# The last chunk of a causal depthwise convolution: diagonal matmuls, VectorE and GpSimd taps replaced by four-lane packs on TensorE

## The chip, the cores and the metric

The kernel runs on 1 core of one Trainium2 chip. The metric is device time in microseconds (us) of one execution. The kernel before took 991.63 us (median of 3 runs, 990.32 to 992.38).

## The reference, cut to what matters

One decoder layer on 576 tokens (512 of a prompt, 8 sequences of 8 sample tokens): a SwiGLU feed-forward part, a token mixer, a second feed-forward part, each behind an RMSNorm with modulation. The mixer's convolution half, on 512 channels:

```
u_conv = a * sigmoid(g)                       # a, g: column blocks of hm @ w_in
conv_ext = concatenate([conv_prev, u_conv])   # 30 earlier positions in front
v = depthwise_causal_conv(conv_ext, w_dw) + b_dw     # 31 taps, per channel
v = silu(layernorm(v, ln_g, ln_b))            # over the 512 channels
mix = concatenate([v, p]) @ w_out             # p: the pooling half
```

## The kernel before, in words

Channels lie on the 128 partitions and tokens along the row, so the convolution's 512 channels are 4 chunks of 128. `conv_p` holds a chunk's 542 prompt positions, `conv_s` its 304 sample positions; a tap k is the window that starts at k, times a weight per channel. Large products are made in two parts each operand (a rounded high part and a low part), three passes a product.

The mixer section of TensorE's program: six units of w_in (`unit`, whose tiles are `tile_a` and `tile_b`), the pooling half's four products (`pool_product`), the taps of the last chunk that are on TensorE (`conv_batch`), the column sums of the LayerNorm (`ln_sum`, ones times `v`), three quarters of a modulation product (`ada_products(6, 0, 3)`), and the first unit of w_out by chunks (`out_chunk(0)` to `(7)`), with the sum of squares (`token_sums`) and the spreading of 1/std (`spread`) between them. `out_chunk(4)` to `(7)` need the normalised `v`.

The taps: VectorE does chunks 0, 1 and 2 one after the other, in PSUM, two instructions a tap (prompt and sample), each waiting for the tap before; the last 3 or 4 taps of each chunk are scaled by ScalarE into `tap_raw` (`scaled_window`) and added by GpSimd (`add_taps`). Of the last chunk (3) VectorE does 9 taps (`last_seeds`, from `glu(3)` on), ScalarE with GpSimd 8, and TensorE 14: for each tap ScalarE makes a 128x128 diagonal of the weights (`diagonal`) and `conv_batch` multiplies it with the window in float32 into `tile_a`. `add_seeds` on GpSimd and two adds on VectorE (L2295, L2296) join the three sums; their semaphore `pe_taps_added` releases `ln_sum(3)`. From `ln_sum_done` VectorE subtracts the mean (`ln_centred`), ScalarE squares, VectorE adds the squares, TensorE sums them (`ln_var_mm`), and so on to `vmix_hi_ready` and `vmix_lo_ready`, for which `out_chunk(4)` waits.

SyncE's queue (L553 on) is in order: the state outputs (L589 to L592) are issued as soon as the last unit of w_in has been read (`tile_read`), then two loads of w_ada (numbers 27 and 28, each waiting until TensorE has used the load three before it), then units of w_out. The order in every queue is written out by hand.

Of the kernel before, what the change touches and what calls it, by code (L numbers as in the profile page):

```python
# [31 lines left out]
P = 128  # L32
# [148 lines left out]
DIAGONALS = 5  # L181
LAST = CONV_CHUNKS - 1
SEED_TAPS = 9
POOL_TAPS = (3, 4, 4, 8)
FIRST_POOL_TAP = tuple(WIDTH - n for n in POOL_TAPS[:LAST]) + (SEED_TAPS,)
ADDED_TAPS = [(c, k) for c in range(CONV_CHUNKS)
              for k in range(FIRST_POOL_TAP[c] + 1, FIRST_POOL_TAP[c] + POOL_TAPS[c])]
PE_TAP0 = SEED_TAPS + POOL_TAPS[LAST]
PE_TAPS = WIDTH - PE_TAP0

# [25 lines left out]
V_ALL = V_COND + KD * ROWS  # L216


def trunk(nc, x_in, w_units, w_ada, w_pool, vectors, conv_state, pool_state,
          y_out, conv_p_out, pool_p_out, conv_s_out, pool_s_out):  # L220
    ctx = ExitStack()
    with ctx:
# [3 lines left out]
        def sem(name):  # L226
            return ctx.enter_context(nc.semaphore(name))
# [37 lines left out]
        last_taps = x_hi_room[:, 1, X_FREE:X_FREE + TOKENS]  # L265
# [49 lines left out]
        def pool_sum(c):  # L315
            return last_taps if c == LAST else v[:, c, :]
# [7 lines left out]
        seed_prompt_ps = tile_b[:, 1, 0:SEQ]  # L324
        seed_sample_ps = ada_ps[:, 1, DEC_BATCH * DEC_SEQ:2 * DEC_BATCH * DEC_SEQ]
# [4 lines left out]
        def ada_slot(a):  # L330
# [57 lines left out]
        seed_tap, tap_begun, tap_scaled, pool_tap, seeds_added = (  # L388
            sem("seed_tap"), sem("tap_begun"), sem("tap_scaled"), sem("pool_tap"), sem("seeds_added"))
# [6 lines left out]
        diag_ready, diag_used, pe_taps_added = sem("diag_ready"), sem("diag_used"), sem("pe_taps_added")  # L396
# [157 lines left out]
        def _(sp):  # L554
# [33 lines left out]
            sp.wait_ge(tile_read[1], plain(OUT))  # L588
            sp.dma_start(conv_p_out, conv_p[:, :, SEQ:]).then_inc(state_out, 16)  # L589
# [27 lines left out]
        def _(pe):  # L617
# [402 lines left out]
            keep_warm(0, 74)  # L1020
# [35 lines left out]
            def conv_batch(b):  # L1056

                if b == 0:
                    pe.wait_ge(tile_read[1], plain(OUT))
                    pe.wait_ge(tile_read[0], plain(OUT))  # L1060
                for kk in range(min(DIAGONALS, PE_TAPS - b * DIAGONALS)):
                    k = PE_TAP0 + b * DIAGONALS + kk
                    pe.wait_ge(diag_ready, b * DIAGONALS + kk + 1)
                    pe.matmul(tile_a[:, 0, 0:SEQ], diag[:, kk, :], conv_p[:, LAST, k:k + SEQ],
                              start=(k == PE_TAP0), stop=(k == WIDTH - 1))
                    mm = pe.matmul(tile_a[:, 1, 0:DEC_BATCH * DEC_SEQ], diag[:, kk, :],
                                   conv_s[:, LAST, DEC_BATCH * k:DEC_BATCH * (k + DEC_SEQ)],
                                   start=(k == PE_TAP0), stop=(k == WIDTH - 1))
                    mm.then_inc(diag_used, 1)
# [31 lines left out]
            out_chunk(1)  # L1101
            pe.wait_ge(ln_sq_added, CONV_CHUNKS - 1)
# [5 lines left out]
            ada_products(6, 3)  # L1108
# [16 lines left out]
        def _(act):  # L1125
# [377 lines left out]
            nc.scalar.activation(cond[:, 0:KD * ROWS], vec[:, V_COND:V_ALL],  # L1503
# [77 lines left out]
            def diagonal(n):  # L1581

                if n < DIAGONALS:
                    act.wait_ge(ident_ready, 1)
                else:
                    act.wait_ge(diag_used, n - DIAGONALS + 1)
                w = V_WDW + LAST * WIDTH + PE_TAP0 + n
                nc.scalar.activation(diag[:, n % DIAGONALS, :], ident[:], ACT.Copy, scale=col(w)).then_inc(diag_ready, 1)

            def diagonals(b):  # L1590

                for n in range(DIAGONALS * b, min(DIAGONALS * (b + 1), PE_TAPS)):
                    diagonal(n)
# [1088 lines left out]
```

## Time and profile before

| | |
|---|---|
| median of 3 runs | 991.63 us (990.32 to 992.38) |
| the profiled execution | 991.29 us |
| its span, first to last instruction | 989.5 us |
| outside the span | 1.8 us |
| granted TensorE clock, mean | 0.996 |
| TensorE matmul busy | 974.2 us (98%) |
| VectorE busy | 671.2 us (68%) |
| ScalarE busy | 544.4 us (55%) |
| GpSimd busy | 618.8 us (63%) |

The profile is read from the whole to the stretch: the busy shares say which engine has no room, the chain of waits says which work follows on which, and the timelines of one engine show in what order and at what pitch its instructions start. A duration in a timeline is from start to end, and matmuls overlap, so the cost of a matmul is the distance between two starts. A float32 matmul has two records. The mixer runs from 428 to 554 us of the span and the stretch of the change from 511 to 546 us.

### The profile page before, as it was taken

How to read it: one execution, taken by the hardware profiler on the slowest of the kernel's cores; microseconds unless marked ns; L12 is line 12 of the kernel's file. 1: busy time of each engine (PE TensorE's matmuls, PEld its weight loads, DVE VectorE, ACT ScalarE, POOL GpSimd, SP SyncE). 2: the span in 40 equal slices, each digit the busy share in tenths (PEclk: the TensorE clock that was granted, in tenths of full speed). 3: DMA queues.
4: the chain of work that ended last, by engine and by line, in shares of the span. 5: the costliest groups of instructions: out<-in, count | busy, mean ns of one | idle time of the engine just before them, and what ended most of it. 6: DMA issues, size and time to landing. Idle time of an engine off the chain costs nothing.

```text
span 989.5 us, 20106 instructions
## 1 busy us (share of the span) xinstructions
PE 974.2 (98%) x7567; PEld 937.3 (95%) x7567; DVE 671.2 (68%) x1386; ACT 544.4 (55%) x1015; POOL 618.8 (63%) x535
## 2 busy tenths in 40 slices
PE   9999999999999999999999999999999999999997
PEld 7799999999999998889986898999999999999996
DVE  3777666677666654459996347967666776667676
ACT  5756554566555552364484337665545665545663
POOL 3257766667766564346997133676766776766773
PEclk9999999999999999999999999999999999999998
DMA  9922322223223427746223821223222322223222
GB/s 357 380 90 85 118 94 89 86 94 122 85 86 138 150 97 260 266 159 250 71 50 159 307 73 60 85 94 121 85 86 87 115 99 86 86 89 125 86 86 97
DMA packets 22718, 127.53 MB, mean 129 GB/s; under 512 B 4192, under 2 KB 7392, under 8 KB 8032
## 3 DMA queue, kind: packets, MB, share of 16 engines
q1 hardware_dynamic: 19744, 105.28, 29.8%
q10 hardware_dynamic: 2880, 20.97, 5.6%
q8 instruction: 61, 1.00, 0.4%
q14 instruction: 33, 0.27, 0.1%
HBM read 123.06 MB, written 3.19 MB: 128 GB/s over the span
## 4 chain that ended last, share of the span: by engine, by line
PE 87%; POOL 6%; DVE 2%; DMA 2%; issue 2%; ACT 1%; DVEq 0%; SPq 0%; POOLq 0%; ACTq 0%
PE tile_a L822 23%; PE tile_b L822 23%; PE ada_ps L822 18%; PE tile_a L657 6%; PE tile_b L657 5%; PE tile_a L795 2%; PE ada_ps L633 2%; PE tile_b L795 2%; POOL w_lo L2335 1%; PE tile_b L678 1%; DMA ada_lo<-w_ada 1%; POOL x_hi_room L2533 1%; POOL sums L2488 1%; PE stat_ps L919 1%; POOL v L2533 1%
## 5 line engine op out<-in xcount | busy, mean ns | idle before, releaser
L2377 POOL TENSOR_TENSOR w_lo<-w_raw,w_hi 128x512 fp32r<-128x512 f32 (+1 forms) x177 | 225.5, 1282 | 92.8 <-ACT w_hi L1175 92.8
L2377 POOL TENSOR_TENSOR w_lo<-s_raw,w_hi 128x512 fp32r<-128x512 f32 (+1 forms) x118 | 152.5, 1294 | 74.7 <-ACT w_hi L1175 74.5
L1175 ACT ACTIVATE w_hi<-w_raw 128x512 fp32r<-128x512 f32 (+1 forms) x177 | 109.4, 619 | 65.3 <-PE ada_ps L822 52.6
L822 PE MATMUL tile_a<-x_hi,w_hi 128*128 128x288 f32 x400 | 117.8, 295 | 0.1
L822 PE MATMUL tile_b<-x_hi,w_hi 128*128 128x288 f32 x400 | 117.7, 294 | 0.0
L822 PE MATMUL tile_a<-x_hi,w_lo 128*128 128x288 f32 x400 | 117.7, 294 | 0.0
L822 PE MATMUL tile_b<-x_hi,w_lo 128*128 128x288 f32 x400 | 117.7, 294 | 0.0
L822 PE MATMUL tile_a<-x_lo,w_hi 128*128 128x288 f32 x400 | 117.6, 294 | 0.0
L822 PE MATMUL tile_b<-x_lo,w_hi 128*128 128x288 f32 x400 | 117.6, 294 | 0.0
L2335 POOL TENSOR_TENSOR w_lo<-w_raw,w_hi 128x2048 fp32r<-128x2048 f32 x13 | 59.8, 4603 | 71.6 <-ACT w_hi L1151 67.7
L822 PE MATMUL ada_ps<-x_hi,w_hi 128*128 128x288 f32 x320 | 94.2, 294 | 0.0
L822 PE MATMUL ada_ps<-x_hi,w_lo 128*128 128x288 f32 x320 | 94.1, 294 | 0.0
L822 PE MATMUL ada_ps<-x_lo,w_hi 128*128 128x288 f32 x320 | 94.1, 294 | 0.0
L2415 POOL TENSOR_TENSOR h_lo<-sq,h_hi 128x288 fp32r<-128x288 f32 x76 | 62.3, 838 | 45.6 <-ACT h_hi L1250 45.6
L822 PEld LDWEIGHTS tile_a<-x_hi,w_hi 128*128 128x128 f32 x400 | 75.1, 188 | 0.3 <-issue 0.3
L822 PEld LDWEIGHTS tile_b<-x_hi,w_lo 128*128 128x128 f32 x400 | 75.1, 188 | 0.0
L822 PEld LDWEIGHTS tile_a<-x_hi,w_lo 128*128 128x128 f32 x400 | 75.1, 188 | 0.0
L822 PEld LDWEIGHTS tile_b<-x_hi,w_hi 128*128 128x128 f32 x400 | 75.1, 188 | 0.0
L822 PEld LDWEIGHTS tile_a<-x_lo,w_hi 128*128 128x128 f32 x400 | 75.1, 188 | 0.0
L822 PEld LDWEIGHTS tile_b<-x_lo,w_hi 128*128 128x128 f32 x400 | 75.1, 188 | 0.0
L1175 ACT ACTIVATE w_hi<-s_raw 128x512 fp32r<-128x512 f32 (+1 forms) x118 | 73.0, 619 | 0.9 <-PE tile_a L822 0.8
L1175 ACT ACTIVATE w_hi<-stat_ps 128x512 fp32r<-128x512 f32 (+1 forms) x118 | 63.8, 588 | 12.0 <-PE tile_a L822 6.2
(352 smaller groups left out, 2970.7 us busy)
## 6 DMA issues: line engine op xcount, KB each, us to landing
w_raw<-w_units SPq DMA_DIRECT2D x78, 1024.0 KB, 4.9
ada_lo<-w_ada SPq DMA_DIRECT2D x16, 1024.0 KB, 7.7
ada_lo<-w_ada ACTq DMA_DIRECT2D x14, 1024.0 KB, 7.5
ada_hi<-w_ada ACTq DMA_DIRECT2D x6, 1024.0 KB, 6.3
x<-x_in SPq DMA_DIRECT2D x4, 576.0 KB, 5.5
y_out<-x SPq DMA_DIRECT2D x8, 288.0 KB, 2.5
x_lo_room<-conv_state SPq DMA_DIRECT2D x1, 480.0 KB, 11.1
conv_s_out<-x_lo_room SPq DMA_DIRECT2D x1, 480.0 KB, 4.7
```

The costliest lines, as they stand in the source:

```text
L633: mm = pe.matmul(ada_bank(s)[32 * g:32 * g + 32, 0:ADA_N], cond_of(k), ada_slot(a)[:, kk, ADA_N * g:ADA_N * (g + 1)], start=(k == 0), stop ...
L657: mm = pe.matmul(ps[:, h, 0:HALF], w_block(w, w_slot, block_col), r(k, h), start=(first and n == 0), stop=(last and n == 2))
L678: mm = pe.matmul(tile_b[:, h, 0:HALF], w_block(w, u % 2, block(1, k)), t(k, h), start=(k == 0 and i == 0), stop=(k == kc - 1 and i == 2))
L795: mm = pe.matmul(tiles[t][:, h, 0:HALF], w_block(w, u % 2, up_block(t, k)), r(k, h), start=(k == 0 and n == 0), stop=(k == KD - 1 and n == 2))
L822: mm = pe.matmul(ps, slot(w, i)[:, P * k:P * (k + 1)], r, start=(first and n == 0 and k == 0), stop=(n == 2 and k == kc - 1), skip_group_c ...
L919: mm = pe.matmul(out[:, j:j + 1], part[:, begin:begin + P], ones[:, 0:1], start=(first and j == 0), stop=(last and j == TOKEN_BLOCKS - 1))
L1175: nc.scalar.activation(slot(w_hi, i, wide(u)), source, ACT.Copy).then_inc(ready, 1)
L2335: nc.gpsimd.tensor_tensor(w_unit(w_lo, side), raw_unit(side), w_unit(w_hi, side).bitcast(F32), ALU.subtract).then_inc(w_lo_ready, 1)
L2377: return nc.gpsimd.tensor_tensor(slot(w_lo, i, n), raw, slot(w_hi, i, n).bitcast(F32), ALU.subtract)
L2415: nc.gpsimd.tensor_tensor(h_slot(h_lo, kk, x_slot), t1_raw[:, n - 1, :], h_slot(h_hi, kk, x_slot).bitcast(F32), ALU.subtract).then_inc(ht_ ...
L2488: nc.gpsimd.tensor_tensor(dst_p[:, first:POOL_P], src_p[:, first:POOL_P], src_p[:, first - d:POOL_P - d], ALU.add)
L2533: nc.gpsimd.tensor_tensor(t, t, tap_raw[:, n % 2, :], ALU.add).then_inc(pool_tap, 1)
```

## The change

TensorE takes all 31 taps of the last chunk. Three of them (28 to 30) stay diagonals. The other 28 are 7 packs of 4 taps: 32 channels (a group g) are copied four times, each copy shifted by one position, onto the 4 x 32 partitions of `shifted_p(g)` and `shifted_s(g)`; a 128x32 matrix `pack(q, g)` has the weights of taps 4q to 4q+3 on four stacked diagonals; one matmul of 128 rows and 32 columns then adds four taps of 32 channels. Four such matmuls, one a group, write the four partition quarters of `tile_a`. The copies are 32 DMAs on SyncE's queue (16 of 32x536 numbers, 16 of 32x256), ahead of the state outputs. GpSimd makes the packs with four instructions (`make_packs`) after `add_taps(0, 2)`. Gone are `last_seeds`, `add_seeds`, the last chunk's 8 taps of ScalarE and GpSimd and 11 of the 14 diagonals. Chunk 2 gets one tap more on VectorE and one less on GpSimd. In TensorE's order, `ln_sum(0)` and `ln_sum(1)` stand ahead of the packs, `ada_products(6, 3)` moves from behind `out_chunk(3)` to ahead of `token_sums`, and the 74 warming transposes at the kernel's start become 54 and three times 6, each six behind a wait for one of the sums of squares.

```diff
-DIAGONALS = 5
+DIAGONALS = 3
 LAST = CONV_CHUNKS - 1
-SEED_TAPS = 9
-POOL_TAPS = (3, 4, 4, 8)
+POOL_TAPS = (3, 4, 3)
...
+COPIES = 4
+LANES = P // COPIES
+PACKS = 7
+PE_TAP0 = COPIES * PACKS
+PACK_P = SEQ + COPIES * (PACKS - 1)
+PACK_S = DEC_BATCH * (DEC_SEQ + COPIES * (PACKS - 1))
...
             sp.wait_ge(tile_read[1], plain(OUT))
+            sp.wait_ge(pooled_ready, GROUPS)
+            sp.wait_ge(pool_tap, len(ADDED_TAPS))
+            for g in range(COPIES):
+                lanes = slice(LANES * g, LANES * (g + 1))
+                for j in range(COPIES):
+                    copy = slice(LANES * j, LANES * (j + 1))
+                    sp.dma_start(shifted_p(g)[copy, :], conv_p[lanes, LAST, j:j + PACK_P]).then_inc(shifted_in, 16)
+                    sp.dma_start(shifted_s(g)[copy, :],
+                                 conv_s[lanes, LAST, DEC_BATCH * j:DEC_BATCH * j + PACK_S]).then_inc(shifted_in, 16)
             sp.dma_start(conv_p_out, conv_p[:, :, SEQ:]).then_inc(state_out, 16)
...
-            keep_warm(0, 74)
+            keep_warm(0, 54)
+            for added in range(4, KD - 1):
+                pe.wait_ge(sq_used, added)
+                keep_warm(0, 6)
             column_sums(0)
...
+            def conv_packs():
+
+                pe.wait_ge(packs_ready, 2)
+                pe.wait_ge(shifted_in, 16 * 2 * COPIES * COPIES)
+                for q in range(PACKS):
+                    first = COPIES * q
+                    for g in range(COPIES):
+                        pe.matmul(tile_a[LANES * g:LANES * (g + 1), 0, 0:SEQ], pack(q, g),
+                                  shifted_p(g)[:, first:first + SEQ], start=False, stop=(q == PACKS - 1))
+                    for g in range(COPIES):
+                        mm = pe.matmul(tile_a[LANES * g:LANES * (g + 1), 1, 0:DEC_BATCH * DEC_SEQ], pack(q, g),
+                                       shifted_s(g)[:, DEC_BATCH * first:DEC_BATCH * (first + DEC_SEQ)],
+                                       start=False, stop=(q == PACKS - 1))
+                mm.then_inc(conv_packed, 1)
...
-            conv_batch(0)
+            conv_diagonals(0, 2)
             pool_product(3)
-            for b in range(1, -(-PE_TAPS // DIAGONALS)):
-                conv_batch(b)
+            conv_diagonals(2, DIAGONALS)
             pe.wait_ge(pmix_full, GROUPS)
-            for c in range(CONV_CHUNKS - 1):
-                ln_sum(c)
+            ln_sum(0)
+            ln_sum(1)
+            conv_packs()
+            ln_sum(2)
             ln_sum(CONV_CHUNKS - 1).then_inc(ln_sum_done, 1)
             ada_products(6, 0, 3)
...
             out_chunk(1)
+            ada_products(6, 3)
             pe.wait_ge(ln_sq_added, CONV_CHUNKS - 1)
...
             out_chunk(3)
-            ada_products(6, 3)
             ada_products(7, 0, 1)
...
-            conv_unrolled(2, 1, 16)
+            conv_unrolled(2, 1, 15)
             glu(3)
-            last_seeds()
-            conv_end(2, 16)
-
-            dve.wait_ge(diag_used, PE_TAPS)
-            dve.wait_ge(seeds_added, 1)
-            vc, t = by_half(v[:, LAST, :]), by_half(last_taps)
-            nc.vector.tensor_tensor(prompt(vc), prompt(t), split2(tile_a[:, 0, 0:SEQ]), ALU.add).then_inc(pe_taps_added, 1)
...
+            conv_end(2, 15)
+
+            dve.wait_ge(conv_packed, 1)
+            vc = by_half(v[:, LAST, :])
+            nc.vector.tensor_scalar(prompt(vc), split2(tile_a[:, 0, 0:SEQ]), col(V_BDW + LAST), None,
+                                    ALU.add).then_inc(pe_taps_added, 1)
...
+            def make_packs():
+
+                nc.gpsimd.tensor_tensor(split2(lane_pairs), split2(ident[:, 0:P // 2]), split2(ident[:, P // 2:]),
+                                        ALU.add).then_inc(lane_step, 1)
+                pool.wait_ge(lane_step, 1)
+                nc.gpsimd.tensor_tensor(lane, lane_pairs[:, 0:LANES], lane_pairs[:, LANES:], ALU.add).then_inc(lane_step, 1)
+                pool.wait_ge(lane_step, 2)
+                for row, first, last in ((packs_row1, 0, 4), (packs_row3, 4, PACKS)):
+                    n = COPIES * (last - first)
+                    nc.gpsimd.tensor_tensor(row.rearrange("p (a m) -> p a m", m=LANES),
+                                            lane.unsqueeze(1).broadcast_to([P, n, LANES]),
+                                            col(V_PACK + COPIES * first, n).unsqueeze(2).broadcast_to([P, n, LANES]),
+                                            ALU.mult).then_inc(packs_ready, 1)
```

## Rows read from the trace of the kernel before

**Rows 1.** The page: busy time of the engines, and the chain by engine.

```profile
PE 974.2 (98%) x7567; PEld 937.3 (95%) x7567; DVE 671.2 (68%) x1386; ACT 544.4 (55%) x1015; POOL 618.8 (63%) x535
...
PE 87%; POOL 6%; DVE 2%; DMA 2%; issue 2%; ACT 1%; DVEq 0%; SPq 0%; POOLq 0%; ACTq 0%
```

**Rows 2.** The stretch of the taps: us, then PE, PEld, DVE, ACT, POOL busy, PEclk, DMA share, GB/s.

```profile
511.20:528.30 17.10, 16.45 (x63) 9.46 (x63) 17.06 (x41) 14.55 (x31) 16.02 (x13) 1.00 0.27 49
```

**Rows 3.** Timeline of PE, 509 to 547 us: start, duration, engine, line, operation.

```profile
509.60 0.42 PE L657 MATMUL tile_b<-x_hi,w_lo 128*128 128x288 f32 x2
...
511.29 1.13 PE L1064 MATMUL tile_a<-conv_p,x_hi_room 128*128 128x512 f32 x2 [0.47 <-DVE x_lo_room L2218]
...
516.72 0.78 PE L981 MATMUL stat_ps<-x_lo,wp_hi 128*128 128x288 f32 x4
...
518.62 1.08 PE L1064 MATMUL tile_a<-conv_p,x_hi_room 128*128 128x512 f32 x2
...
519.71 1.08 PE L1064 MATMUL tile_a<-conv_p,x_hi_room 128*128 128x512 f32 x2
...
528.26 4.10 PE L1078 MATMUL stat_ps<-v,ones 128*128 128x288 f32 x16
532.29 2.80 PE L633 MATMUL ada_ps<-ada_lo,cond 128*32 128x256 f32 x48
...
539.05 1.28 PE L919 MATMUL stat_ps<-ones,mean_ab 128*128 128x1 f32 x10 [0.60 <-DVE mean_ab L2310]
...
546.24 0.53 PE L795 MATMUL tile_a<-x_hi,w_hi 128*128 128x288 f32 x2
```

**Rows 4.** Timeline of DVE: the gate of chunk 3, one tap's pitch, the joining add.

```profile
510.43 0.68 DVE L2216 TENSOR_TENSOR conv_p<-sil,tile_b 128x512 f32<-128x512 f32 x1
...
519.04 0.74 DVE L2240 SCALAR_TENSOR_TENSOR ada_ps<-conv_p,vec,ada_ps 128x512 f32<-128x512 f32 x1
...
519.89 0.74 DVE L2240 SCALAR_TENSOR_TENSOR ada_ps<-conv_p,vec,ada_ps 128x512 f32<-128x512 f32 x1
...
529.40 0.69 DVE L2295 TENSOR_TENSOR v<-x_hi_room,tile_a 128x512 f32<-128x512 f32 x1 [0.19 <-POOL x_hi_room L2539]
```

**Rows 5.** Timeline of POOL: the idle time after `add_taps(0, 2)`, the last tap of chunk 2 kept, two low parts.

```profile
460.50 4.63 POOL L2335 TENSOR_TENSOR w_lo<-w_raw,w_hi 128x2048 fp32r<-128x2048 f32 x1 [4.06 <-ACT w_hi L1151]
...
508.70 1.45 POOL L2533 TENSOR_TENSOR v<-v,tap_raw 128x576 f32<-128x576 f32 x1
...
512.84 2.81 POOL L2523 TENSOR_TENSOR x_lo<-full,x_hi 128x576 fp32r<-128x576 f32 x2
```

**Rows 6.** Timeline of SP: the first two of the four state outputs, issued back to back.

```profile
511.32 0.62 SPq L589 DMA_DIRECT2D conv_p_out<-conv_p  x1
511.99 0.63 SPq L590 DMA_DIRECT2D conv_s_out<-x_lo_room  x1
```

**Rows 7.** Issues of w_ada and of x_in on SP: ns min/median/max.

```profile
L561 SPq DMA_DIRECT2D ada_lo<-w_ada x16: 327/328/511, 3.1 to 545.5; - x16
...
L557 SPq DMA_DIRECT2D x<-x_in x4: 412/432/452, 1.2 to 2.6; - x4
```

**Rows 8.** From issue to landing, us: y_out, pool_s_out, and w_ada number 27 (issued 533.4).

```profile
y_out<-x SPq DMA_DIRECT2D x8, 288.0 KB, 2.5
...
pool_s_out<-x_hi_room SPq DMA_DIRECT2D x1, 240.0 KB, 5.3
...
ada_lo<-w_ada SPq DMA_DIRECT2D x1, 1024.0 KB, 5.0
```

**Rows 9.** A stretch at the kernel's end, PE idle (columns as in Rows 2).

```profile
984.00:986.00 2.00, 0.00 (x0) 0.00 (x0) 0.88 (x3) 0.00 (x0) 0.84 (x2) 0.50 0.83 296
```

**Rows 10.** Timeline of the kernel's start: warming transposes, squares added, first sums.

```profile
2.15 10.24 PE L989 MATMUL tile_a<-ident 128*128 128x128 f32 x74 [2.15 <-POOL ident L2452]
...
8.19 4.21 DVE L1739 TENSOR_TENSOR mean_ab<-mean_ab,sq 128x576 f32<-128x576 f32 x5 [0.81 <-ACT sq L1280]
...
12.55 1.25 PE L919 MATMUL stat_ps<-ones,mean_ab 128*128 128x1 f32 x10 [0.16 <-DVE mean_ab L1739]
```

More of the change, by code:

```diff
@@ L180 @@
 POOL_S = (POOL_PAD + DEC_SEQ) * DEC_BATCH
[L181 removed]
+DIAGONALS = 3
 LAST = CONV_CHUNKS - 1
[L183 to L186 removed]
+POOL_TAPS = (3, 4, 3)
+FIRST_POOL_TAP = tuple(WIDTH - n for n in POOL_TAPS)
+ADDED_TAPS = [(c, k) for c in range(LAST)
               for k in range(FIRST_POOL_TAP[c] + 1, FIRST_POOL_TAP[c] + POOL_TAPS[c])]
[L188 to L189 removed]
+COPIES = 4
[4 more added lines that the diff above has]
+PACK_S = DEC_BATCH * (DEC_SEQ + COPIES * (PACKS - 1))
 def added_before(c):
@@ L313, in trunk, with shifted_p, shifted_s, pack @@
         acc_ps = stat_ps[:, :, 0:HALF]
-        def pool_sum(c):
-            return last_taps if c == LAST else v[:, c, :]
+        def shifted_p(g):
+            room = (sums if g < 2 else tap_raw).rearrange("p a n -> p (a n)")
+            return room[:, g % 2 * PACK_P:(g % 2 + 1) * PACK_P]
+        def shifted_s(g):
+            return sq.rearrange("p a n -> p (a n)")[:, g * PACK_S:(g + 1) * PACK_S]
+        def pack(q, g):
+            row, n = (packs_row1, q) if q < 4 else (packs_row3, q - 4)
+            return row[:, n * P + g * LANES:n * P + (g + 1) * LANES]
         def sample_ps(c):
@@ L1054, in _, with conv_diagonals @@
             pool_product(2)
-            def conv_batch(b):
-                if b == 0:
+            def conv_diagonals(first, last):
+                if first == 0:
                     pe.wait_ge(tile_read[1], plain(OUT))
                     pe.wait_ge(tile_read[0], plain(OUT))
[L1061 to L1069, printed above, removed]
+                for n in range(first, last):
+                    k = PE_TAP0 + n
+                    pe.wait_ge(diag_ready, n + 1)
+                    pe.matmul(tile_a[:, 0, 0:SEQ], diag[:, n, :], conv_p[:, LAST, k:k + SEQ], start=(n == 0), stop=False)
+                    pe.matmul(tile_a[:, 1, 0:DEC_BATCH * DEC_SEQ], diag[:, n, :],
+                              conv_s[:, LAST, DEC_BATCH * k:DEC_BATCH * (k + DEC_SEQ)], start=(n == 0), stop=False)
+            def conv_packs():
[11 more added lines that the diff above has]
+                mm.then_inc(conv_packed, 1)
             def ln_sum(c):
@@ L1579, in pmix_round, with diagonals @@
                 nc.scalar.activation(at_plain(x_hi, g), by_half(full[:, g % 2, :]), ACT.Copy).then_inc(pmix_hi_ready, 1)
[L1581 to L1593, printed above, removed]
+            def diagonals():
+                act.wait_ge(ident_ready, 1)
+                for n in range(DIAGONALS):
+                    w = V_WDW + LAST * WIDTH + PE_TAP0 + n
+                    nc.scalar.activation(diag[:, n, :], ident[:], ACT.Copy, scale=col(w)).then_inc(diag_ready, 1)
             def scaled_window(out, c, k, done):
@@ L1624, in _ @@
             glu_gate(1)
-            diagonals(0)
+            diagonals()
             pool_scale(0)
@@ L1648, in _ @@
             pmix_read(1)
-            tap_scale(7, 8)
             pool_round(3)
```

63 lines of the change are left out of this document (18 added, 45 removed).

## The prediction

> **What bounds the kernel now.** I read the busy shares first: TensorE is busy 98% of the span, and the chain of waits lies on it for 87% [rows 1]. So the time is TensorE's program plus its waits, and the question is when `out_chunk(4)` starts, the first work behind the change that the change doesn't move; from there the two programs are alike. Second, the stretch of the taps: 17.1 us with TensorE, VectorE and GpSimd all busy for 16 to 17 us, at full clock [rows 2]. Four engines share the last chunk and finish together. Third, TensorE's timeline [rows 3]: taps from 511.29 to 528.26, the four `ln_sum` to 532.29, `ada_products(6, 0, 3)`, a wait of 0.60 us for the squares at 539.05, and `out_chunk(4)` at 546.24. What the new kernel must beat is 546.24.
>
> **The change, part by part.**
>
> *The gate.* All of chunk 3 waits for `glu(3)`. VectorE ran it at 510.43, straight behind its taps [rows 4], while the tile it reads was done at 509.60 + 0.42 = 510.02 [rows 3]. One tap less stands ahead of it (0.85 us, the distance from 519.04 to 519.89 [rows 4]), so it moves forward by 0.4 us, and TensorE and SyncE start at 510.9 instead of 511.3. GpSimd's last tap, for which the copies also wait, ends at 508.70 + 1.45 = 510.15 [rows 5] and sets nothing.
>
> *The copies.* 32 DMAs now stand on SyncE's queue. The trace has no DMA from SBUF to SBUF and none of 32 rows, so I bound it. The pitch of issues: `conv_p_out` to `conv_s_out`, 512 runs each, is 0.67 us, of which 0.62 is the issue and 0.05 a gap [rows 6]; loads with 256 runs (x_in) take 0.43 and with 128 runs (w_ada) 0.33 at the least [rows 7]. The upper end is 0.67. A straight line through the three sizes gives 0.26 for 32 runs, with the gap 0.31; below that, down to 0.1, nothing in the rows points, but nothing shows that a fixed part of 0.2 us exists for so small a copy either. I take 0.36, between the line and the smallest row with its gap (0.38), since 128 runs is the nearest size. From the last issue to landing: 2.5 us, as y_out, the quickest in these rows; 5.3 is the upper end (pool_s_out, behind three others) [rows 8]. The copies are there at 510.9 + 31 x 0.36 + 2.5 = **524.6**.
>
> The Trainium skill speaks against this way of copying: DMA: Bandwidth & Descriptors, section Rules for kernel authors, asks to join small transfers into one, since under 64 KB mostly overhead is paid; here are 16 of 69 KB and 16 of 33 KB. Its fixed cost of about 2.0 us a DMA in place of my 2.5 would bring the copies 0.5 us earlier; y_out's 2.5 for 288 KB agrees roughly. Four outputs issued within 2.7 us landed within 5.3 each, so here the fixed costs overlap, and it is the issuing that adds up.
>
> *TensorE until the copies are there.* Three tap pairs at 1.09 (518.62 to 519.71), `pool_product(3)` 0.9, and a wait of some 0.6 for its evacuation (GpSimd's two low parts, 2.81 us, start 1.4 us earlier than at 512.84 because a tap ahead of them is gone [rows 5]): 515.7. Then `ln_sum(0)` and `(1)`, half of the 4.03 us from 528.26 to 532.29 [rows 3]: 517.8. From there TensorE has nothing to do until 524.6, for nearly 7 us. Everything later needs either the copies or `tile_a`. This is the step on which the forecast rests.
>
> *The packs.* `ada_products` has the same form, 128 rows by 32 columns in four partition quarters: 48 records in 2.80 us are 6 groups of four, 0.45 us a group of 256 columns [rows 3]. One such float32 product alone would take 0.43 at full clock, so the four run side by side. 512 columns cost 0.9; the 64 sample columns between 0.1 (a quarter of 0.45) and 0.45 (if the eight records set the pace), I take 0.28. Seven packs: 7 x 1.18 = 8.3 us, ends 7.0 and 9.5. Against that, the 14 diagonals with their waits took 17.0 us.
>
> *Behind the packs.* `ln_sum(2)` covers VectorE's bias add (0.9 us, like the add at 529.40 [rows 4]); chunk 2 itself is done at about 522.5, since 9 taps less and one more leave 8 x 0.85 of the 529.2 away. `ln_sum(2)` and `(3)` are 2.05 us, then the path from 532.29 to 546.24 is the old one, 13.95 us, less the wait of 0.60: GpSimd's low part of the w_out unit, which held the squares back, now ends before 522, 13 us early. Sum: copies + 8.3 + 2.05 + 13.35 = copies + 23.7, so **548.3**, against 546.24: **2.1 us later**. The break-even is copies at 522.5.
>
> *The moved `ada_products(6, 3)`.* It needs load 27, issued when the first quarter is used (1.1 us behind 532.29, at 533.4) and landing 5.0 later [rows 8], so 6.1 us behind the start of `ada_products(6, 0, 3)`. TensorE comes to it after 2.7 + 3.4 = 6.1. Price 0, up to 1 us if the load is slower. It puts the sum of squares 0.9 us later on TensorE; the squares are ready before it, and the normalised `v` comes about when `out_chunk(4)` does: 0 to 0.5, taken as 0. The load's queue is free again at 510.9 + 32 x 0.36 + 2.7 (four outputs) = 525.1, long before; with pitches of 0.67 at 535, still about in time.
>
> *The clock.* In all stretches of the taps the granted clock is 1.00 (2.4 GHz) [rows 2]; at the kernel's end, where TensorE stops, it is 0.50 (1.2 GHz) [rows 9]. So a gap of 7 us should bring it down before the packs. How long it stays down once work resumes no row shows: 0 us lost if it returns at once, 8.3 if all seven packs run at half of it. I take 2.0, a quarter, as half clock for two packs: the new work is dense. Half-clocked work afterwards would be more. The skill's TensorE: Matmul & The Clock Gate, Part 1, agrees in kind: it calls the throttled state the default, released by activity.
>
> *With one answer.* `make_packs`: 992 elements a row in four instructions, at 1.45 us for 576 some 2.5 to 3 us, in 4.06 us of idle time before 460.50 [rows 5]; twice that would delay a low part for which TensorE has no wait in this trace. ScalarE's and GpSimd's removed taps: nothing, neither is late afterwards. The start: 54 transposes at 0.138 end at 9.6, then three times 0.83 against sums 0.84 apart, ending at the same 12.4, where TensorE waited 0.16 anyway [rows 10]: 0, at most 0.3.
>
> **Sum.** 991.3 (the profiled execution; 0.3 below the median of 991.6, which is less than the runs' spread) + 2.1 + 2.0 = **995.4 us**.
>
> **The rivals.** A difference of 0.2%, 2.0 us, is about what a measurement of this kernel can tell from none.
>
> *The copies come early (faster).* Place: SyncE's queue. If a copy of 32 runs is issued in 0.15 us, the copies land at 518.0, TensorE hardly waits and keeps its clock; the end is 518 + 23.7 = 541.7, or 4.5 us earlier: 986.8. It decides for faster from a pitch of 0.30 downwards (with the clock kept), and clearly from 0.24. For it: issue times fall with the number of runs [rows 7]. Against it: from 256 to 128 runs they fall by only 0.1 us.
>
> *The clock holds or comes back at once.* The same waiting, without the 2.0: 993.4, and 991.8 with the pitch of 0.31. This is inside, or on the edge of, no difference. For it: the recovery is not in the trace. Against it: rows 9.
>
> *The copies are slower.* At the 0.67 of the state outputs they land at 534.2, 11.7 us behind the old end with everything behind them: 1005. For it: it is the pitch of the only writes from these tensors. Against it: these have sixteen times the runs.
>
> *The packs don't run side by side.* Then 28 pairs at 1.09 replace 8.3 us: 22 more, 1017. The `ada_products` rows speak plainly against it. That the change does not do what it says (packs that add other taps or leave some out) would not alter the time of the instructions, which is all the sum uses.
>
> **How the numbers follow.** The forecast case (copies between 523 and 528, clock lost in part) 0.56, own range 993 to 1000; clock kept 0.17; early copies 0.13; slow copies 0.10; packs in series 0.02; the rest 0.02. Within the forecast case a small part ends below 2 us. So faster 0.13, same 0.20, slower 0.67. The range takes in pitches to 0.47 and half the packs at half clock above, 1001.5, and most of the early case below, 988.5; outside are the slow copies and the best of the early ones.
>
> **What would show it.** Right: 32 issues on SyncE 0.3 to 0.4 us apart; TensorE idle from about 518 to 524 or 525, waiting for a DMA; granted clock 0.50 in that gap and shortly after; a pack 1.2 us at full clock; `out_chunk(4)` 2 to 5 us later. Wrong: an issue pitch under 0.25 or over 0.5, a gap shorter than 4 us, a clock of 1.00 throughout, packs of 2 us or more at full clock, or a new wait behind `out_chunk(1)` for load 27.

## The result, and the profile after

The kernel after takes 1003.71 us (median of 5 runs, 1002.14 to 1006.75), the kernel before 992.26 us (5 runs, 990.32 to 992.38) in the same comparison: a ratio of 1.0119 with a 95% interval of 1.0105 to 1.0134. It is slower by 1.2%, where 0.4% was forecast, and lies 2.2 us above the range. The profiled execution is the 1006.75 one, the slowest of the five; its span is 1004.7 us and its mean granted clock 0.986.

The page, as in [rows 1]. TensorE is busy for 2 us more, and its share fell: of the 15.2 us that were added to the span, 13 are idle TensorE.

```profile
PE 976.3 (97%) x7633; PEld 936.7 (93%) x7633; DVE 664.3 (66%) x1370; ACT 533.7 (53%) x986; POOL 608.1 (61%) x530
```

TensorE's timeline, which answers to [rows 3]:

```profile
514.04 1.13 PE L1090 MATMUL tile_a<-conv_p,x_hi_room 128*128 128x512 f32 x2 [0.18 <-DVE x_lo_room L2238]
...
518.88 2.18 PE L1116 MATMUL stat_ps<-v,ones 128*128 128x288 f32 x8
536.37 1.07 PE L1101 MATMUL tile_a<-sums,x_hi_room 128*32 128x512 f32 x2 [15.31 <-DMA sq<-x_lo_room]
...
538.26 1.09 PE L1101 MATMUL tile_a<-sums,x_hi_room 128*32 128x512 f32 x2
...
543.10 0.61 PE L1101 MATMUL tile_a<-sums,x_hi_room 128*32 128x512 f32 x2
...
544.07 0.61 PE L1101 MATMUL tile_a<-sums,x_hi_room 128*32 128x512 f32 x2
...
546.13 2.37 PE L1116 MATMUL stat_ps<-v,ones 128*128 128x288 f32 x8
548.43 2.80 PE L656 MATMUL ada_ps<-ada_lo,cond 128*32 128x256 f32 x48
...
554.53 1.07 PE L656 MATMUL ada_ps<-ada_lo,cond 128*32 128x256 f32 x16
555.53 1.28 PE L942 MATMUL stat_ps<-ones,mean_ab 128*128 128x1 f32 x10
...
561.87 0.54 PE L818 MATMUL tile_a<-x_hi,w_hi 128*128 128x288 f32 x2
```

TensorE waits 15.31 us for the last copy. A pack takes 1.9 us at first (from 536.37 to 538.26) and 0.97 at the end (543.10 to 544.07). `out_chunk(4)` starts at 561.87 where it started at 546.24.

The granted clock over that stretch (columns as in [rows 2]): 1.00 until 525, 0.50 through the rest of the wait and through the first packs, 1.00 again from 542.

```profile
523.00:525.00 2.00, 0.00 (x0) 0.00 (x0) 2.00 (x7) 0.00 (x0) 1.89 (x2) 1.00 0.37 92
525.00:530.00 5.00, 0.00 (x0) 0.00 (x0) 0.78 (x3) 0.00 (x0) 0.00 (x0) 0.51 0.31 78
530.00:536.30 6.30, 0.00 (x0) 0.00 (x0) 0.00 (x0) 0.00 (x0) 0.00 (x0) 0.50 0.28 71
536.30:542.00 5.70, 5.63 (x45) 1.89 (x49) 0.00 (x0) 0.00 (x0) 0.00 (x0) 0.50 0.73 148
542.00:546.20 4.20, 4.20 (x77) 1.75 (x69) 0.00 (x0) 0.00 (x0) 0.00 (x0) 0.98 0.00 0
```

SyncE's queue: the first copies, one from the middle and the last, which answer to [rows 6].

```profile
514.07 0.63 SPq L609 DMA_DIRECT2D sums<-conv_p  x1
514.74 0.59 SPq L610 DMA_DIRECT2D sq<-x_lo_room  x1
515.38 0.59 SPq L609 DMA_DIRECT2D sums<-conv_p  x1
...
524.24 0.59 SPq L609 DMA_DIRECT2D tap_raw<-conv_p  x1
...
534.36 0.58 SPq L610 DMA_DIRECT2D sq<-x_lo_room  x1
```

From 514.07 to 534.36 there are 31 distances of 0.65 us on average, 0.59 of it the issue (the time for which one DMA instruction holds the queue). A copy of 32 runs costs the queue what a state output of 512 runs costs. Meanwhile 71 to 92 GB/s are moved with the DMA engines busy for 0.28 to 0.37 (the rows above): they have room, the issuing has none. The last copy lands 2.0 us behind its issue (536.37 less 534.36).

### The profile page after: what moved, and what is told of

It is laid out like the page before. It is cut to its first block, busy times and chain, and to the rows that moved or that the text cites. A ratio compares the mean times of both kernels' runs of the same rounds, so it can differ in the third digit from the quotient of the medians.

```text
span 1004.7 us, 20215 instructions
## 1 busy us (share of the span) xinstructions
PE 976.3 (97%) x7633; PEld 936.7 (93%) x7633; DVE 664.3 (66%) x1370; ACT 533.7 (53%) x986; POOL 608.1 (61%) x530
## 4 chain that ended last, share of the span: by engine, by line
PE 95%; SPq 2%; DVE 1%; ACT 1%; issue 0%; POOL 0%; DMA 0%; DVEq 0%; POOLq 0%; ACTq 0%
PE tile_a L845 23%; PE tile_b L845 23%; PE ada_ps L845 18%; PE tile_a L680 8%; PE tile_b L680 7%; PE tile_a L818 3%; PE ada_ps L656 3%; PE tile_b L818 2%; PE tile_a L1012 1%; PE tile_b L701 1%; SPq L609 1%; PE ada_ps L1024 1%; SPq L610 1%; PE tile_a L1101 1%; PE stat_ps L942 1%; PE tile_a L730 1%
```

## The experiments

Each kernel was run beside the kernel before; "before" is its median on the same chip in the same comparison. All kernels made from the one after have the 74 warming transposes in one piece. "The gate" is the start of TensorE's first diagonal, the first work that waits for `glu(3)`. Every trace is of one execution.

**1. The split of the warming put back.** In the profiled execution the gate comes 3.1 us later than the sum had it (514.04 against 510.9), and this is there before the change's stretch begins: from 16 to 23 us the clock is down. The split was the suspect.

```diff
-            keep_warm(0, 54)
-            for added in range(4, KD - 1):
-                pe.wait_ge(sq_used, added)
-                keep_warm(0, 6)
+            keep_warm(0, 74)
```

> The changed kernel with the 74 warming transposes in one piece again. In the profile of the changed kernel the granted clock fell to 0.50 from about 17 to 23 us, and everything behind it runs 3.1 us late; the kernel before shows 1.00 there. Theory A: the split warming, with its two waits of 0.2 us, brings the clock down, in some executions. Then the clock is 1.00 in the first 40 us, SyncE's copies start at 511.0 instead of 514.1, and the median goes from 1003.7 to about 1001, with a smaller spread. Rival: the fall is chance and has nothing to do with the split; then the median stays within 1 us of 1003.7.

Measured: 1004.04 us (1003.11 to 1004.31), before 992.0, ratio 1.0126 (1.0111 to 1.0142). Nothing is won, and the clock at the start falls all the same (0.50 from 16 to 18 us). The wait for the copies is 15.27 us, the packs take 8.55. The split is not the cause.

**2. The split alone, in the kernel before.**

```diff
-            keep_warm(0, 74)
+            keep_warm(0, 54)
+            for added in range(4, KD - 1):
+                pe.wait_ge(sq_used, added)
+                keep_warm(0, 6)
```

> The kernel before with only the warming of the change (54 transposes and three times 6 behind waits). Theory A (the split brings the clock down): slower than before by up to 3 us in some executions, so a median of 992 to 995.5 and a spread of about 3 us; in the profile, if it is such an execution, a clock of 0.50 between 16 and 24 us. Rival (chance): no difference, 991 to 993, clock 1.00.

Measured: 991.8 us (990.91 to 992.77), ratio 0.9999 (0.999 to 1.0008). The split costs nothing; experiments 1 and 2 agree.

**3. No copies.** The packs read the unshifted `conv_p` and `conv_s` in place, with the same shapes; the copies and the wait for them are left out.

```diff
-                pe.wait_ge(shifted_in, 16 * 2 * COPIES * COPIES)
...
-                                  shifted_p(g)[:, first:first + SEQ], start=False, stop=(q == PACKS - 1))
+                                  conv_p[:, LAST, first:first + SEQ], start=False, stop=(q == PACKS - 1))
```

> The changed kernel with 74 transposes in one piece and without the 32 copies and the wait for them: the packs read the unshifted windows, so four taps in one pack all see the first one's window. Same packs, same matmuls. Theory: the copies' issuing is all that the change loses by. TensorE then has no gap: 4.8 us from the gate at 511.0, two column sums 2.05, seven packs at full clock 7 x 0.97 = 6.8, two column sums and the join 2.3, then the old path 13.3, so out_chunk(4) at about 540.3, 5.9 us ahead of the kernel before: 986 to 987. Rival: the packs or the moved products have a price of their own that the gap hides (chunk 2 on VectorE late, load 27 late): then 989 or more.

Measured: 987.0 us (986.21 to 988.66), before 992.0, ratio 0.9957 (0.9942 to 0.9973). TensorE's timeline of this kernel:

```profile
515.99 2.18 PE L1105 MATMUL stat_ps<-v,ones 128*128 128x288 f32 x8
518.10 1.07 PE L1090 MATMUL tile_a<-conv_p,x_hi_room 128*32 128x512 f32 x8
...
519.10 1.04 PE L1090 MATMUL tile_a<-conv_p,x_hi_room 128*32 128x512 f32 x8
...
525.03 2.37 PE L1105 MATMUL stat_ps<-v,ones 128*128 128x288 f32 x8
```

The packs follow `ln_sum(1)` without a gap and take 6.93 us, 0.97 to 1.00 each. So the arithmetic of the change is worth 5 us, and the copies cost it 17.

**4. The sample copies on ScalarE's queue**, behind `pmix_round(3)`, the prompt copies on SyncE's as before.

```diff
-                    sp.dma_start(shifted_s(g)[copy, :],
+                    act.dma_start(shifted_s(g)[copy, :],
```

> The changed kernel with 74 transposes in one piece and the 16 sample copies issued from ScalarE's queue (behind its last evacuation of the pooling half, at about 516.5) instead of SyncE's. Theory: the time to issue, 0.63 us a copy on one queue, sets when the copies are there. SyncE's 16 end at about 523, ScalarE's 16 at 516.5 + 16 x 0.63 + 2 = 528.5, 5 us ahead of the changed kernel's 533.3; the clock is still lost, so about 1001 - 5 = 996. Rival: the moving of the data (32 rows to 32 rows) sets it; then two queues bring nothing, 1000 to 1001, and the issues on both queues grow to about 1.2 us.

Measured: 1001.64 us (999.63 to 1002.73), ratio 1.0094 (1.0078 to 1.0111). SyncE's half is out by 523.1 (10.2 us after its start), but ScalarE comes to its own 4.8 us after the gate, and takes 0.72 us for each on average (0.62 is the median, one took 1.49):

```profile
517.71 11.59 ACTq L1688 DMA_DIRECT2D sq<-x_lo_room  x16
```

The packs start 19.3 us after the gate in place of 22.2: 3 us, where the theory had 5. SyncE's pitch did not grow (0.64), so the rival's reason does not hold. Half of the issues elsewhere is a help only as far as the other queue is free, and its pitch is no shorter.

**5. The gap filled**, to see what the clock alone costs: 126 transposes into `tile_b` between `ln_sum(1)` and the packs.

```diff
             ln_sum(1)
+            keep_warm(1, 126)
             conv_packs()
```

> The kernel after, with the 74 warming transposes in one piece and 126 further transposes into the idle tile_b between ln_sum(1) and the packs, so that TensorE is busy while the copies come; nothing else changes. Theory: the gap costs twice, once as waiting and once in the clock. The seven packs then take 7 x 0.97 = 6.8 us in place of 9.8 (in the 74-transpose kernel 8.4), so the time falls by 1.6 to 3 us, and the clock at the packs reads 1.00. If what lowers the clock at 16 to 23 us has to do with the gap's clock, the start reads 1.00 as well and 1 to 3 us more go: 998 to 1001. Rival: the clock at the packs is not decided by TensorE's own idling; then 1004 as before. The copies themselves stay where they are, so nothing under 997.

Measured: 1003.51 us (1001.8 to 1005.52), ratio 1.0112 (1.0091 to 1.0133), against 1.0126 of experiment 1, which is no difference. TensorE in this kernel, and then its granted clock:

```profile
519.37 13.92 PE L1012 MATMUL tile_b<-ident 128*128 128x128 f32 x126
535.40 0.62 PE L1098 MATMUL tile_a<-sums,x_hi_room 128*32 128x512 f32 x2 [2.12 <-DMA sq<-x_lo_room]
```

```profile
533.30:535.40 2.10, 0.00 (x0) 0.03 (x1) 0.00 (x0) 0.00 (x0) 0.00 (x0) 1.00 0.27 66
535.40:536.30 0.90, 0.90 (x8) 0.32 (x12) 0.00 (x0) 0.00 (x0) 0.00 (x0) 0.93 0.66 156
536.30:539.90 3.60, 3.60 (x37) 1.50 (x33) 0.00 (x0) 0.00 (x0) 0.00 (x0) 0.54 1.03 191
539.90:544.00 4.10, 4.10 (x76) 1.84 (x68) 0.00 (x0) 0.00 (x0) 0.00 (x0) 1.00 0.02 4
```

The clock stayed at 1.00 under the transposes. They were too few by 2 us, and the clock fell at 536.3, when TensorE had idled 2.12 us and was already back at work; two packs ran at half of it, and the packs took 8.62 us. So this run does not show the packs at full clock behind a filled gap, and what full filling would bring was not measured; neither theory nor rival is settled. That the waiting itself is the larger part follows from other traces: the packs took 9.76 us in the kernel after and 6.93 in kernel 3, so the clock accounts for about 3 of the 17 us.

**6. What an issue costs, by itself.** The kernel before with ten probe DMAs on SyncE's queue, ahead of the state outputs.

```diff
+            probes = [
+                (room[32:64, 0:536], conv_p[0:32, LAST, 1:537]),
+                (room[64:96, 0:536], conv_p[64:96, LAST, 0:536]),
+                (room[96:128, 0:512], conv_p[0:32, LAST, 0:512]),
+                (room[0:32, 1080:1088], conv_p[32:64, LAST, 0:8]),
+                (room[32:64, 1080:1088], conv_p[64:96, LAST, 0:8]),
+                (room[:, 540:1076], conv_p[:, LAST, 0:536]),
+                (room[0:32, 0:536], w_units[0][0:32, 0:536]),
...
```

> The kernel before, with ten probe DMAs on SyncE's queue behind the last pooled sum, from and to SBUF unless said otherwise, in this order: 32 rows of 536 to shifted partitions; 32 rows of 536 to the same partitions; 32 rows of 512; 32 rows of 8 shifted by 32 partitions, twice; 128 rows of 536; 32 rows of 536 from HBM; 32 rows of 256, twice; 128 rows of 64. What is read is the time from one issue to the next. Theory A: one issue costs about 0.6 us whatever its rows, bytes or partitions, because both ends are in SBUF and so each has to be described per row: then the 32-row ones from HBM are shorter (0.33), the 128-row ones longer. Theory B: a fixed 0.6 us for any DMA at this place: all ten within 0.55 to 0.65, the one from HBM too. Theory C: rows set it: 128 rows near 2 us, 32 near 0.6. The time of the kernel rises by up to 6 us or not at all, which is not the question here.

Measured (993.34 us, one run, before 992.53): the queue's issue durations by tile, ns min/median/max, with the first and last start.

```profile
L604 SPq DMA_DIRECT2D sums<-conv_p x7: 583/592/630, 513.6 to 519.3; - x7
L604 SPq DMA_DIRECT2D sums<-x_lo_room x2: 517/554/590, 518.1 to 518.7; - x2
L604 SPq DMA_DIRECT2D sums<-w_units x1: 588/588/588, 517.5 to 517.5; - x1
```

Theory B holds: 0.52 to 0.63 us for 1 KB as for 268 KB, for 32 rows as for 128, for shifted partitions or the same, from SBUF or from HBM. All ten go into SBUF, and among them neither size nor source changes the price; that it is not the same for every DMA at this place, kernel 7 shows (0.34 and 0.42 for two writes to HBM). So fewer and larger ones look like the remedy, and the next experiments make them.

**7. Through HBM, eight reads.** The last chunk is written out (two DMAs) and each group's four shifted copies come back in one DMA of 128 rows, since an HBM address can step by one number from copy to copy.

```diff
+            sp.dma_start(hbm_p, conv_p[:, LAST, :]).then_inc(to_hbm[0], 16)
...
+                return bass.AP(tensor=src.tensor, offset=src.offset, ap=[[step, COPIES], list(src.ap[0]), [1, n]])
...
+                sp.dma_start(shifted_p(g), four_shifts(hbm_p, g, 1, PACK_P)).then_inc(shifted_in, 16)
```

> The kernel after, with the 74 warming transposes in one piece and the 32 copies made another way: the last chunk is written to two buffers in HBM (two DMAs) and read back by eight DMAs of 128 rows, each of which brings one group's four shifted copies (HBM can be addressed so, SBUF rows cannot). The same bytes arrive, with 10 issues in place of 32. Theory (the number of issues sets when the packs start): writes landed 2.5 to 3.5 us after the gate, eight issues of 0.33 to 0.63, landing 2 to 5: copies at the gate plus 9 to 13, where they were at 22.3; TensorE waits 2 to 6 us in place of 15.3, and the clock falls less or not at all. Time 989 to 996. Rival (the bytes set it, 1.6 MB into SBUF): the issues are short but the landings stretch, copies at the gate plus 18 or more, 1000 and over.

Measured: 1005.01 us (1004.52 to 1006.15), ratio 1.0133 (1.0114 to 1.0152). The time is the rival's; its reason, the bytes, is refuted by experiment 11, which moves the same bytes. SyncE's queue:

```profile
511.38 0.34 SPq L606 DMA_DIRECT2D hbm_p<-conv_p  x1
511.77 0.42 SPq L607 DMA_DIRECT2D hbm_s<-x_lo_room  x1
513.88 1.28 SPq L617 DMA_DIRECT2D sums<-hbm_p  x2
515.21 1.65 SPq L617 DMA_DIRECT2D tap_raw<-hbm_p  x2
516.90 10.05 SPq L620 DMA_DIRECT2D sq<-hbm_s  x4
```

Four reads are out in 3 us, then the queue stalls: 2.5 us for each of the last four. The DMA engines are busy for 0.26 and move 97 GB/s:

```profile
520.00:525.00 5.00, 0.00 (x0) 0.00 (x0) 3.09 (x8) 0.00 (x0) 2.22 (x2) 0.74 0.26 97
```

The share stays near 0.26 while work stands in line, about a quarter. That only a quarter of the engines worked is a guess here; experiment 11 tests it.

**8. The same, prompt first.** TensorE does the 28 prompt matmuls behind the prompt copies alone, then the 28 sample matmuls.

```diff
-                pe.wait_ge(shifted_in, 16 * 2 * COPIES)
+                pe.wait_ge(shifted_in, 16 * COPIES)
...
+                mm.then_inc(conv_packed, 1)
+                pe.wait_ge(sample_in, 16 * COPIES)
+                for q in range(PACKS):
...
```

> As the one through HBM, and TensorE does the 28 prompt matmuls of the packs first, behind the prompt copies alone, then the 28 sample matmuls behind the sample copies, and VectorE adds the bias to the prompt part as soon as that is done. Theory: the sample copies (4 issues and half of the bytes) come in while TensorE works on the prompt part, so the packs start 1.5 to 3 us earlier and end as much earlier: 1.5 to 2.5 us less than the kernel through HBM, thus 988 to 993 and under the kernel before if that one is at 990 to 994. Rival: with matmuls of one kind together a pack loses the overlap of its long and short matmuls, and nothing is won.

Measured: 998.96 us (997.7 to 999.42), ratio 1.0073 (1.0055 to 1.0091). The packs start 17.2 us after the gate in place of 24.5, a gain of 6 us in the time and not 2, because with slow transfers the sample half is worth much more. The sample matmuls together cost 0.9 us (56 records in 0.97), so nothing is lost by the new order.

**9. Eight copies from SBUF to SBUF.** The expectation of 7 held that SBUF rows cannot be read so. With the rows outermost they can, as this kernel shows: the address steps inside a partition, so one DMA reads 32 rows four times, a shift apart, and writes 128 rows in the order row 4l + j. The outermost count is 32 and no longer 4. The packs' rows are ordered to match (the lane pattern in `make_packs` and the order of the weights).

```diff
-                for j in range(COPIES):
-                    copy = slice(LANES * j, LANES * (j + 1))
-                    sp.dma_start(shifted_p(g)[copy, :], conv_p[lanes, LAST, j:j + PACK_P]).then_inc(shifted_in, 16)
+                return bass.AP(tensor=src.tensor, offset=src.offset, ap=[list(src.ap[0]), [step, COPIES], [1, n]])
...
+                sp.dma_start(shifted_p(g), four_shifts(conv_p[lanes, LAST, :], 1, PACK_P)).then_inc(shifted_in, 16)
```

> The kernel after, with the 74 warming transposes in one piece and the 32 copies made by 8 DMAs from SBUF to SBUF: each takes one group's 32 rows and writes the four shifted copies side by side, row 4l + j instead of 32j + l, and the packs' rows are ordered to match. The same bytes, a quarter of the issues, and no way through HBM. Theory (the number of issues is what costs): eight issues at the pitch of 0.63 us of the probe kernel, whatever their size, are 5.0 us; with a landing of 2.0 to 2.8 the copies stand at the gate plus 7.1 to 8, where TensorE has its own work until the gate plus 7. So it waits 0 to 1 us, the clock stays, the packs take 6.8: within 1 us of the kernel without copies, 986 to 989, thus 0.4 to 0.6% under the kernel before. Rival (bytes or their spread over the DMA engines, as in the kernel through HBM, where 100 GB/s were moved): 1.6 MB at 100 GB/s are 16 us, copies at the gate plus 17 or so, 997 to 1001.

Measured: 992.68 us (990.82 to 995.72, 11 runs), before 992.25, ratio 1.0002 (0.999 to 1.0015). Between theory and rival: 11 us better than 32 copies, 5 short of no copies. SyncE's queue and TensorE in this kernel:

```profile
511.32 1.28 SPq L611 DMA_DIRECT2D sums<-conv_p  x2
512.65 3.32 SPq L611 DMA_DIRECT2D tap_raw<-conv_p  x2
516.01 3.68 SPq L614 DMA_DIRECT2D sq<-x_lo_room  x4
```

```profile
521.99 0.62 PE L1101 MATMUL tile_a<-sums,x_hi_room 128*32 128x512 f32 x2 [3.75 <-DMA sq<-x_lo_room]
```

Five of the eight issues take 0.60 to 0.64, but three take 1.46 to 1.81, and the landings stretch to 4.5 and 5.3 us for the prompt copies. The copies are there 10.7 us after the gate, not 7 to 8. While they flow, the DMA engines are busy for 0.78 and move 197 GB/s (first line below), where the 32 copies had 0.28 to 0.37: the number of issues is no longer the whole price. What stretches them is not shown; it is not the bytes alone, for kernel 11 brings in the same bytes at 284 GB/s. The second line is mostly of the time after the last copy has landed at 521.99. TensorE's 3.75 us of idling left the clock at 1.00 in this execution (991.17 us, mean clock 0.996); of the eleven two, of 994.0 and 994.7 us, have a mean clock of 0.991, and of these there is no trace.

```profile
515.00:520.00 5.00, 3.24 (x14) 1.99 (x12) 5.00 (x13) 3.23 (x3) 5.00 (x2) 1.00 0.78 197
520.00:525.00 5.00, 3.01 (x52) 1.41 (x56) 3.03 (x8) 0.00 (x0) 2.08 (x2) 1.00 0.98 205
```

**10. Eight copies, prompt first**: kernel 9 with the edit of 8.

```diff
+            for g in range(COPIES):
+                lanes = slice(LANES * g, LANES * (g + 1))
+                sp.dma_start(shifted_p(g), four_shifts(conv_p[lanes, LAST, :], 1, PACK_P)).then_inc(shifted_in, 16)
...
+                sp.dma_start(shifted_s(g), four_shifts(conv_s[lanes, LAST, :], DEC_BATCH, PACK_S)).then_inc(sample_in, 16)
...
+                pe.wait_ge(sample_in, 16 * COPIES)
```

> As the one with eight copies, and the four prompt copies are issued first, the prompt matmuls of the packs wait for these alone, the sample matmuls come behind them, and VectorE's bias add on the prompt part starts as soon as that part is done. Theory: copies of the prompt at the gate plus 4.5 to 5.5, of the sample at plus 7 to 8, both before TensorE asks for them, so no wait at all: 0 to 1 us less than the kernel with eight copies, 985.5 to 988. Rival (bytes bind): as there, but half of the bytes are hidden, 3 to 6 us less than that one.

Measured: 987.92 us (987.64 to 990.2, 5 runs), before 992.25, ratio 0.9955 (0.9942 to 0.9969). This kernel beats the one before and the one after. TensorE waits 1.52 us for the prompt copies, and nothing for the sample ones:

```profile
520.40 0.62 PE L1102 MATMUL tile_a<-sums,x_hi_room 128*32 128x512 f32 x2 [1.52 <-DMA tap_raw<-conv_p]
...
526.41 0.99 PE L1109 MATMUL tile_a<-sq,x_hi_room 128*32 128x64 f32 x56
```

**11. Through HBM by lanes**: kernel 8 with the outermost count of the reads 32 in place of 4, the rows in the order of 9.

```diff
-ap=[[step, COPIES], list(src.ap[0]), [1, n]]
+ap=[list(src.ap[0]), [step, COPIES], [1, n]]
```

> The kernel through HBM with the prompt first, changed in one thing: the eight reads go by lanes first and shifts second (outermost count 32) instead of shifts first (outermost count 4), into rows 4l + j. Theory: the slow transfers of the kernels through HBM (100 GB/s with the DMA engines 0.26 to 0.30 busy) come from the outermost count of 4 putting all the work on a quarter of the engines; with 32 they spread, the busy share and the rate rise two to four times, the prompt copies land at the gate plus 6.5 to 9 in place of 17, and the time is 986 to 990. Rival: reads from HBM of rows shifted by 4 bytes are slow in themselves; then the rate stays near 100 GB/s and the time at 999.

Measured: 987.84 us, one run. The order of two loops in an address moves the start of the packs from 17.2 to 9.4 us after the gate, and the DMA engines from 0.25 to 0.91 in the same stretch (kernel 8, then this one):

```profile
515.00:520.00 5.00, 2.65 (x12) 1.64 (x10) 5.00 (x13) 2.88 (x3) 5.00 (x2) 0.97 0.25 93
515.00:520.00 5.00, 2.65 (x12) 1.63 (x10) 5.00 (x13) 2.87 (x3) 5.00 (x2) 1.00 0.91 284
```

This is the rule of the Trainium skill's DMA: Bandwidth & Descriptors, section Why a DMA increments its semaphore by 16 and not by 1: a DMA is spread over the largest number of engines up to 16 that divides the slowest dimension of both sides. By it an outermost 4 gives four engines, 32 gives sixteen; shares of 0.25 and 0.91 agree.

**12. The moved product back.** Kernel 10 with `ada_products(6, 3)` behind `out_chunk(3)` again.

```diff
-            ada_products(6, 3)
             pe.wait_ge(ln_sq_added, CONV_CHUNKS - 1)
...
             out_chunk(3)
+            ada_products(6, 3)
```

> The kernel with eight copies and the prompt first, with ada_products(6, 3) back behind out_chunk(3) as in the kernel before. Theory (the move costs and brings nothing, as priced): the squares are added before TensorE comes to the sum of squares or within a microsecond of it, so without the 1.0 us of products in front TensorE waits there for 0 to 1 us and does the products later for 1.0: the same time within 0.1% or 0 to 0.6 us more. Rival (the moved product lies on the way from the bias add to 1/std): the variance comes 1.0 us earlier, out_chunk(4) finds its data sooner and up to 1 us is won, 987 or less.

Measured: 988.67 us (987.43 to 990.37, 9 runs), before 992.26, ratio 0.9965 (0.9955 to 0.9976). The intervals overlap: the move costs and brings nothing that can be measured. In the traces, counted from the gate, the sum of squares starts 1.2 us earlier without the moved product (23.7 us against 24.9), as the rival said, but `out_chunk(4)` only 0.4 us earlier (30.8 against 31.2), which is less than the spread of either kernel's runs.

The stretch in all kernels with packs, from their traces, us. "Start" is from TensorE's first diagonal to the first pack, "wait" TensorE's idle time ahead of it (in 5 what the transposes left), "packs" from the first to `ln_sum(2)`. The last column is worked out: 987.0 of kernel 3, plus the start's excess over its 6.93, plus that of the packs.

| kernel | start | wait | packs | worked out | measured |
|---|---|---|---|---|---|
| after | 22.33 | 15.31 | 9.76 | 1005.2 | 1003.7 |
| 1, warming in one piece | 22.24 | 15.27 | 8.55 | 1003.9 | 1004.0 |
| 3, no copies | 6.93 | 0 | 6.93 | 987.0 | 987.0 |
| 4, two queues | 19.26 | 12.23 | 9.57 | 1002.0 | 1001.6 |
| 5, gap filled | 22.81 | 2.12 | 8.62 | 1004.6 | 1003.5 |
| 7, through HBM | 24.53 | 17.50 | 8.65 | 1006.3 | 1005.0 |
| 8, and prompt first | 17.24 | 10.24 | 9.59 | 1000.0 | 999.0 |
| 9, eight copies | 10.69 | 3.75 | 6.92 | 990.8 | 992.7 |
| 10, and prompt first | 8.53 | 1.52 | 6.93 | 988.6 | 987.9 |
| 11, HBM by lanes | 9.37 | 2.42 | 6.93 | 989.4 | 987.8 |
| 12, product back | 8.63 | 1.60 | 6.93 | 988.7 | 988.7 |

Two numbers, when the copies are there and how long the packs take (which the clock decides), give the time of every kernel within 2 us.

## Why the prediction was wrong

The direction and the mechanism held; the forecast case did not. **The step that failed is the pitch of the copies' issues.** The prediction took 0.36 us, between a line through issue times that seemed to fall with the number of runs and the smallest of them, and put the copies at the gate plus 13.7. Measured: 0.65 and 22.3. These 8.6 us are as much as the 8.3 by which the median lies above the forecast; the other deviations below nearly cancel, which is luck and not foresight. Its own upper end, 0.67, was the truth: the rival with slow copies (1005, chance 0.10) is what happened. The row for it was in hand [rows 6]: the first two of the only DMAs issued at this very place in this very queue took 0.62 and 0.63. It was set aside because those have 512 runs, and rows 7, from loads at other times, were read as a law of the number of runs. Experiment 6 shows that rows, bytes and source do not set the issue time of a copy into SBUF here.

Point by point, by its steps:

- *The gate.* 0.4 us earlier, TensorE bound: the wait ahead of the first diagonal fell from 0.47 to 0.18 us. In kernels 3, 8 and 11 the gate is at 510.7 to 511.2. Right. In the profiled execution of after it is at 514.04, because the clock fell at the kernel's start (last section).
- *Landing* 2.5 us: measured 2.0. *The idle time* starts where `ln_sum(1)` ends, 7.0 us behind the gate, as worked out (6.9).
- *The packs.* 7 x 1.18 = 8.3 was too dear: side by side they run, at 0.97 to 1.00 each, 6.93 in all, just below the lower end of 7.0.
- *The clock.* 2.0 us was taken; in the packs 1.6 (kernel 1) to 2.8 (after: 9.76 less 6.93) was lost. The rows had shown no duration for this, so the 2.0 was a choice that came out well. The clock was at 0.50 in the gap and returned after the first packs, as the prediction had it in kind. The Trainium skill's TensorE: Matmul & The Clock Gate, Part 1, agrees that the low level is the default and that activity releases it.
- *Behind the packs.* From their end to `out_chunk(4)` 15.4 was worked out and 15.74 measured; no wait for load 27, none for the squares. Right for this kernel. In kernels 4, 5, 7 and 9 TensorE did wait for that load, by 0.56, 0.29, 0.44 and 0.41 us, within the "up to 1 us" that was allowed. Experiment 12 finds no price for the moved product that its intervals could tell from 0.
- *The Trainium skill's advice to join small transfers* was cited in the prediction and then outweighed by the low pitch. Kernels 9 and 10 bear it out: a quarter of the DMAs, 11 and 16 us less.
- *The break-even*, copies at the gate plus 11.6 (522.5 less 510.9), is not confirmed. With the measured packs (6.93) and the measured 15.74 behind them it would lie at 12.7, and kernel 9, with its copies at 10.7, should be 2 us faster than before. Its `out_chunk(4)` starts 1.1 us earlier than before's in the traces (545.11 against 546.24), but its median is level with before. The wait of 0.41 for load 27 and a gate 0.4 us later than 510.9 are the difference between 2 and 1.1; where the 1.1 goes behind `out_chunk(4)` is open.
- *The upper bound* of the range, 1001.5, is 0.5 more than its terms give: a pitch of 0.47 adds 3.4 us and half the packs at half clock add 2.1 (4.1 in place of 2.0), 1000.9 in all.

## What to carry to other kernels

Price a queue's issues by what the same queue issues at the same place, not by a line through sizes, and count the issues first: 32 small copies were 20 us of serial work on an otherwise idle queue. Join them by putting the repetition inside the address (one DMA for four shifts), keep an outermost count on both sides that spreads over all DMA engines, and let the consumer start on the part that comes first: the same 1.6 MB then cost 1.5 us of waiting in place of 15.3, and the change that lost 1.2% wins 0.45%.

## What the runs showed of the hardware

**The clock also falls at the kernel's start, in some executions, whatever the kernel.** The profiled executions of after, 1, 4, 6, 10 and 12 have a granted clock of 0.50 to 0.62 between 16 and 18 us; those of before and 2, 3, 5, 7, 8, 9, 11 have 1.00. Kernel 6 is the kernel before up to 511 us, and kernels 9 and 10 have the same start, so neither the change nor the long gap makes it. In all of the six TensorE idled between 12 and 14 us, by 0.08 us in after and up to 1.04 in kernel 4; of kernel 10:

```profile
12.00:14.00 2.00, 1.31 (x12) 1.24 (x12) 0.64 (x1) 1.97 (x3) 0.00 (x0) 1.00 1.04 438
16.00:18.00 2.00, 2.00 (x12) 1.71 (x9) 0.19 (x1) 1.93 (x4) 1.36 (x1) 0.50 1.05 430
18.00:20.00 2.00, 2.00 (x16) 1.53 (x14) 0.23 (x1) 0.00 (x0) 2.00 (x2) 0.69 0.91 344
```

The busy time from 12 to 14 is 0.96 to 1.92 of 2 us in the six, 2.00 in seven of the other eight and 1.84 in before, which kept its clock with more idling than after had. So the idling goes with the fall without fixing it. TensorE waited there for the first sums of squares, 0.69 us in kernel 10 and not at all in kernel 9, against 0.16 in before [rows 10]. It is worth up to 3 us (in after the gate comes 3.1 us late) and may be a part of the spread of each kernel's runs. By as much the profiled execution of after lies above the median; the other four have no trace.

**How long TensorE idles does not alone decide whether the clock falls.** 3.75 us of it in kernel 9's profiled execution left 1.00 in the stretch; 2.12 us in kernel 5, behind a row of transposes, was followed by 3.6 us at half. What makes the difference stays open.

**The issue time of a DMA is neither constant nor a matter of size.** Writes of whole rows to HBM took 0.34 and 0.42 us on the same queue at the same place (kernel 7) where the ten probes took 0.52 to 0.63 and the loads of w_ada 0.33. For copies into SBUF kernel 6 rules out source, rows and bytes; what is left, such as writing to HBM or whole rows, was not tried by itself. And while earlier transfers are under way, the issue itself can stretch: 1.46 to 1.81 us for three of eight in kernel 9, 2.5 on average for four in kernel 7, where the outermost count was 4. A high share of the DMA engines is not enough for it: in kernel 11 the last four issues took 0.60 each at a share of 0.91.
